# Pooling prefix sums on GpSimd, ahead of the rotary work, with one dependency name per channel group

## The chip, the cores and the metric

The kernel runs on 8 cores of one Trainium2 chip. Each core has its own program with the same instructions: 2048 prompt positions (16 tiles of 128 rows), one more prompt tile ahead of them for the sliding window, and 16 of the 128 sample sequences (one tile of 128 rows). No core talks to another. The metric is the device time of the slowest core in microseconds (us), lower is better; the median of three runs before the change is 1339.19 us (1338.57 to 1339.27).

## The reference, cut to what matters

One decoder layer, in two parts that the kernel calls phase A and phase B:

```python
h = RMSNorm(x);  [q | k | v | u] = h @ w_in
attn = sliding-window attention over rope(q), rope(k), v (8 heads, 2 kv heads, window 128, sinks)
# pooling of u: 512 channels in 4 groups g = 0..3, window w = 2, 4, 8, 16
for g, w in enumerate((2, 4, 8, 16)):
    win = sum of the last w positions of u[..., g*128:(g+1)*128]
    pooled_g = (win / min(pos + 1, w) - u) @ pool_w[g]
x += RMSNorm(concat(RMSNorm(attn), RMSNorm(pooled * pool_scale)) @ w_out)      # end of phase A
x += RMSNorm(relu(RMSNorm(x) @ w_up)^2 @ w_down);  x += sigmoid(gate) * (p @ w_ple)   # phase B
```

The change is in the pooling and in the order of the work of phase A. Phase B (from 641 us of the trace to its end) is not touched.

## The kernel before, in words

**Groups.** Phase A goes through five groups (`groups`, index `gi`): the prompt's tiles four at a time in groups 0 to 3 (group 0 has the extra tile too), and the sample tile alone as group 4. A group has two stages. The first projects the whole group (N = 512 columns): the q, k, u and v chunks of `w_in`, rotary on q and k, and the pooling input `rT`. The second goes tile by tile: S1 is attention, S2norm divides by the softmax's sums, S2pool multiplies `rT` by the pooling weights, S2stats and S2cat normalise, S2b transposes, S3 is the product with `w_out` ("mix", line 804) and S3add adds it to `xall`. S1 of tile `ti + 1` is issued between S2stats and S2b of tile `ti`.

**The next group's inputs.** While tile `ti` of a group is worked on, tile `ti` of the next group is normalised: A1a (squares and the power on GpSimd), A1s (VectorE writes `xn`), A1b (8 TensorE transposes at line 214, then a VectorE copy to `hT` at line 220). In the kernel before, A1b comes behind S3 for every tile.

**Who does what in the first stage.** TensorE runs `proj_chunk` (line 537: 8 matmuls accumulate one chunk in one PSUM bank): two q pairs and a k pair into banks 0 to 3 in turn, then u chunks of g = 0 to 3 into banks 4 to 7, then v. `rope_pair` (lines 516 to 522) is six VectorE operations for each pair. ScalarE copies each u chunk into its part of `ubuf` (line 693; line 689 for the 16 columns ahead of them in group 0). Then A3 does the pooling on VectorE: for group g it makes g + 1 additions (line 597), each over up to 527 columns and each on the result of the one before, alternating the scratch tiles `sA` and `sB`; then one scalar_tensor_tensor (line 605) divides by the window, takes `ubuf` off and writes `rT`. That is ten additions and four of the others in a prompt group. Group 0 has two more short operations for each g (lines 609, 612). In the sample group the additions were on GpSimd before as well (line 636).

**End of a group.** GpSimd saves what the next group needs: S3add of the last tile, then copies of the last block of `kT` and `vE`, and of the last 16 columns of `ubuf` through `sA` to its front (lines 860 to 865).

**What sets the order.** Nothing is planned: each engine runs its instructions in the order in which the program lists them. `Sched` adds a wait where an instruction reads or writes a name that an earlier one wrote or read; a name is a string, as "ubuf", "sA", "rT", or a tuple, as ("ps", 6) for a PSUM bank. Two instructions on one name wait for each other, whether they touch the same columns or not.

Of the kernel before, what the change touches and what calls it, by code (L numbers as in the profile page):

```python
# [9 lines left out]
AF = mybir.ActivationFunctionType  # L10
# [91 lines left out]
def build_nc():  # L102
# [224 lines left out]
    POOL(lambda e: e.memset(ubuf[:, :, 0:16], 0.0), w=["ubuf"])  # L327
    POOL(lambda e: e.memset(sA[:], 0.0), w=["sA"])
    POOL(lambda e: e.memset(sB[:], 0.0), w=["sB"])

# [253 lines left out]
    def A3(gi, tiles, real, ntr, sample, n):  # L584
        n = ntr * 128
        if not sample:
            for g in range(4):
                w_ = 2 << g
                cur = ubuf[:, g, :]
                cres = "ubuf"  # L590
                width = 16 + n
                step = 1
                bufs = [(sA, "sA"), (sB, "sB")]
                bi = 0
                while step < w_:
# [4 lines left out]
                    if step > 1:  # L600
                        pass
                    cur, cres = dstt, dres_
                    step *= 2
                    bi ^= 1
                DVE(lambda e, cur=cur, g=g, w_=w_, n=n: e.scalar_tensor_tensor(
                    out=rT[:, g, 0:n], in0=cur[:, 16:16 + n], scalar=1.0 / w_, in1=ubuf[:, g, 16:16 + n],
                    op0=ALU.mult, op1=ALU.subtract), r=[cres, "ubuf"], w=["rT"])
                if gi == 0:
                    DVE(lambda e, cur=cur, g=g: e.tensor_tensor(out=sA[:, 0:16] if cur is not sA else sB[:, 0:16],
                                                                in0=cur[:, 16:32], in1=invcnt_b[:, g, :], op=ALU.mult),  # L610
                        r=[cres, "invcnt_b"], w=["sA", "sB"])
                    DVE(lambda e, cur=cur, g=g: e.tensor_tensor(out=rT[:, g, 0:16],
                                                                in0=sA[:, 0:16] if cur is not sA else sB[:, 0:16],
                                                                in1=ubuf[:, g, 16:32], op=ALU.subtract),
                        r=["sA", "sB", "ubuf"], w=["rT"])
            if gi == 3:
                for g in range(4):
                    PE(lambda e, g=g, n=n: e.transpose(out=ps[0:15, 6, g * 128:(g + 1) * 128],
                                                       in_=ubuf[:, g, 16 + n - 15:16 + n], identity=ident_f[:]),
                       r=["ubuf", "ident_f"], w=[("ps", 6)])  # L620
                ACT(lambda e: e.activation(out=uo[0:15, :], in_=ps[0:15, 6, :], func=AF.Copy), r=[("ps", 6)], w=["tmpA"])
                DMA_SP(uout_p[:, :], uo[0:15, :], "d_uop", r=["tmpA"], w=["uout_p"])
        else:
            for g in range(4):
                POOL(lambda e, g=g: e.tensor_copy(out=us[:, g, :, 15:23],
                                                  in_=ubuf[:, g, 16:144].rearrange("c (b t) -> c b t", b=16)),
                     r=["ubuf"], w=["us"])
                w_ = 2 << g
                cur = us[:, g, :, :]
                cres = "us"  # L630
                step = 1
                bufs = [(usA, "sA"), (usB, "sB")]
                bi = 0
                while step < w_:
                    dstt, dres_ = bufs[bi]
                    POOL(lambda e, cur=cur, dstt=dstt, step=step: e.tensor_tensor(
                        out=dstt[:, :, step:23], in0=cur[:, :, step:23], in1=cur[:, :, 0:23 - step], op=ALU.add),
                        r=[cres], w=[dres_])
                    cur, cres = dstt, dres_
                    step *= 2  # L640
                    bi ^= 1
                DVE(lambda e, cur=cur, g=g, w_=w_: e.scalar_tensor_tensor(
                    out=rT[:, g, 0:128].rearrange("c (b t) -> c b t", b=16), in0=cur[:, :, 15:23], scalar=1.0 / w_,
                    in1=us[:, g, :, 15:23], op0=ALU.mult, op1=ALU.subtract), r=[cres, "us"], w=["rT"])
            for g in range(4):
                PE(lambda e, g=g: e.transpose(out=ps[:, 6, g * 128:(g + 1) * 128], in_=ubuf[:, g, 16:144],
                                              identity=ident_f[:]), r=["ubuf", "ident_f"], w=[("ps", 6)])
            ACT(lambda e: e.activation(out=uo[:], in_=ps[:, 6, :], func=AF.Copy), r=[("ps", 6)], w=["tmpA"])
            for b in range(16):
                DMA_SP(uout_s[b, 7:15, :], uo[b * 8:(b + 1) * 8, :], "d_uos", r=["tmpA"], w=[("uout_s", b)])  # L650

    A1(0)
    for gi, tiles in enumerate(groups):
# [7 lines left out]
        if gi == 0:  # L661
            kv_segs = [(0, 128, 0), (128, 512, 128)]
        else:
            kv_segs = [(128, ntr * 128, 128)]
        pair_i = 0
        for (ca, cb_, dest, di) in PAIRS:
            if dest == "q":
# [4 lines left out]
            for (sc0, sn, stc) in segs:  # L672
# [6 lines left out]
                else:  # L679
# [1 line left out]
                    if (gi == 3 and sc0 == 128) or sample:  # L681
                        f32off = (sn - 128)
                    rope_pair(bA, bA + 1, stc, sn, kT[:, 0, sc0:sc0 + sn], kT[:, 1, sc0:sc0 + sn], "kT", f32dst=f32off)
        for g in range(4):
            for (sc0, sn, _stc) in kv_segs:
                ub = 4 + g
                proj_chunk(ub, 6 + g, sc0, sn)
                if sc0 < 128:
                    ACT(lambda e, g=g, ub=ub: e.activation(out=ubuf[:, g, 0:16], in_=ps[:, ub, 112:128],
                                                           func=AF.Copy), r=[("ps", ub)], w=["ubuf"])  # L690
                else:
                    ucol = 16 + sc0 - 128
                    ACT(lambda e, g=g, sn=sn, ucol=ucol, ub=ub: e.activation(out=ubuf[:, g, ucol:ucol + sn],
                                                                             in_=ps[:, ub, 0:sn], func=AF.Copy),
                        r=[("ps", ub)], w=["ubuf"])
# [133 lines left out]
        for ti, t in enumerate(real):  # L829
            S2pool(ti)  # L830
            S2stats(ti)
            if pend is not None:
                S3add(*pend)
                pend = None
            nh = A1a(gi + 1, nxt[ti]) if ti < len(nxt) else None
            if ti + 1 < ntr:
                S1(ti + 1, real[ti + 1], hook=lambda rd, r, ti=ti: S2cat(ti) if (rd == 0 and r == 1) else None)
            else:
                S2cat(ti)
            S2b(ti, t)  # L840
# [12 lines left out]
            if ti == 0 and gi == 1:  # L853
                late_loads()
# [442 lines left out]
```

How the kernel before makes its waits and increments, by code:

```python
        def emit(engname, eng):  # L1149
            for op in S.ops:
                if op["eng"] != engname:
                    continue
                for (k, v) in op["waits"]:
                    eng.wait_ge(sems[k], v)
                if op["fn"] is None:
                    continue
                inst = op["fn"](eng)
                if op["sig"]:
                    inst.then_inc(sems[op["semkey"]], 16 if op["dma"] is not None else 1)
            if engname == "sp":
                for k, v in final_waits.items():
                    eng.wait_ge(sems[k], v)
```

## Time and profile before

| | before |
|---|---|
| time, median of 3 runs | 1339.19 us |
| the profiled execution's own time | 1338.16 us |
| its span on the slowest core (core 0) | 1336.6 us |
| span of the eight cores | 1328.5 to 1336.6 us |
| busy: TensorE, VectorE, ScalarE, GpSimd | 75%, 33%, 28%, 16% |

The profile has one row for an instruction or a run of equal ones: its start, its length, its engine and line, what it writes and reads, and in square brackets how long the engine sat idle ahead of it and which instruction released it. PE is TensorE, DVE VectorE, ACT ScalarE, POOL GpSimd. The first instructions' start is time zero. A first stage of a group begins with the first row of line 537 (71.12, 196.35, 302.27, 407.77 and 511.57 us for groups 0 to 4).

### The profile page before, as it was taken

Reading aid. Unit: us, or ns where it says so; the run is one execution under the profiler, and the core shown is the slowest. Engines: PE = TensorE matmul, PEld = TensorE weight load, DVE = VectorE, ACT = ScalarE, POOL = GpSimd, SP = SyncE. Lnnn points to the kernel's source line nnn. Section 1 sums busy time; section 2 is a strip of 40 time slices with the busy share of each in tenths; the row PEclk is TensorE's granted clock in tenths of the full one; section 3 lists DMA queues with packets and bytes.
Section 4 is the critical chain, followed back from the end, with each engine's and each line's share of the span. In section 5 each row is a group of like instructions: output and inputs, shape, how many; then the busy total and the mean of one; then the engine's idle time right before and its main releaser. Section 6 shows DMA issues by size and latency. Waiting matters only on the chain.

```text
span 1336.6 us, 16315 instructions; the slowest of 8 cores (1328.5 to 1336.6 us)
## 1 busy us (share of the span) xinstructions
PE 1006.5 (75%) x5588; PEld 507.7 (38%) x5588; DVE 444.3 (33%) x702; ACT 372.9 (28%) x712; POOL 217.5 (16%) x321
## 2 busy tenths in 40 slices
PE   0176758758767764696599879989799879997895
PEld 0043424324433433363244434444344434444552
DVE  0354436446445243000322243331432133413412
ACT  0213423332341431433232133310332124303212
POOL 3100320221231124000202011111012011201202
PEclk9996678668678576555699889999899889998997
DMA  8942272932432350200754323543135332553560
GB/s 169 243 114 33 39 106 32 91 46 32 48 48 28 43 64 10 35 1 1 178 197 153 111 95 98 166 154 120 38 134 189 118 127 87 205 163 126 179 251 32
DMA packets 47597, 137.12 MB, mean 103 GB/s; under 512 B 8045, under 2 KB 27373, under 8 KB 37228
## 3 DMA queue, kind: packets, MB, share of 16 engines
q1 hardware_dynamic: 19884, 108.29, 24.0%
q0 software_dynamic: 27632, 27.79, 16.5%
q8 instruction: 46, 0.75, 0.2%
q14 instruction: 35, 0.29, 0.1%
HBM read 154.39 MB, written 28.44 MB: 137 GB/s over the span
## 4 chain that ended last, share of the span: by engine, by line
PE 65%; DVE 12%; issue 8%; ACT 6%; DMA 5%; POOL 2%; SPq 1%; DVEq 0%; ACTq 0%; POOLq 0%
PE ps L1026 18%; PE ps L996 16%; PE ps L804 8%; PE ps L537 6%; PE ps L1070 5%; PE ps L453 3%; PE ps L447 3%; DMA ang<-pos 2%; PE ps L456 2%; PE ps L214 2%; DMA ring<-scr_up 2%; DVE catT L220 2%; DVE ffbuf L1043 2%; PE ps L488 2%; DVE sA L597 1%
## 5 line engine op out<-in xcount | busy, mean ns | idle before, releaser
L996 PE MATMUL ps<-hT,ring 128*128 128x512 bf16 (+2 forms) x1280 | 255.3, 360 | 39.9 <-ACT hr L1001 32.3
L1026 PE MATMUL ps<-ring,h1T 128*128 128x512 bf16 x1088 | 243.5, 387 | 0.9 <-DMA ring<-scr_dn 0.9
L996 PEld LDWEIGHTS ps<-hT,ring 128*128 128x128 bf16 x1280 | 127.8, 101 | 162.5 <-issue 57.5
L1026 PEld LDWEIGHTS ps<-ring,h1T 128*128 128x128 bf16 x1088 | 107.8, 99 | 133.6 <-issue 11.0
L1003 DVE TENSOR_TENSOR h1T<-hr 128x512 bf16<-128x512 bf16 (+2 forms) x160 | 86.3, 546 | 168.5 <-ACT hr L1001 168.3
L1001 ACT ACTIVATE hr<-ps 128x512 bf16<-128x512 f32 (+2 forms) x160 | 84.2, 532 | 180.6 <-PE ps L996 152.6
L804 PE MATMUL ps<-wo,catT 128*128 128x512 bf16 x272 | 100.2, 549 | 29.5 <-DVE catT L220 25.3
L203 POOL TENSOR_SCALAR stat<-stat 128x1 f32<-128x1 f32 (+1 forms) x86 | 19.0, 220 | 564.4 <-ACT junk L783 244.3
L537 PE MATMUL ps<-hT,wi 128*128 128x512 bf16 (+1 forms) x448 | 86.3, 358 | 24.3 <-DVE hT L220 16.2
L1035 DVE COPY ffbuf<-ps 128x512 f32<-128x512 f32 x34 | 23.5, 692 | 211.8 <-ACT junk L1033 211.8
L214 PE MATMUL ps<-ident_b,xn 128*128 128x128 bf16 x280 | 24.6, 239 | 77.9 <-POOL stat L203 55.8
L1092 POOL TENSOR_TENSOR xall<-xall,ffbuf 128x1024 f32<-128x1024 f32 x17 | 40.1, 2362 | 249.8 <-DVE ffbuf L1088 154.7
L1033 ACT ACTIVATE junk<-ps 128x512 bf16<-128x512 f32 x34 | 20.3, 597 | 205.6 <-PE ps L1026 204.5
L461 ACT ACTIVATE PT<-ps 128x512 bf16<-128x512 f32 x100 | 57.4, 593 | 56.9 <-PE ps L456 55.6
L804 PEld LDWEIGHTS ps<-wo,catT 128*128 128x128 bf16 x272 | 34.8, 132 | 91.0 <-issue 85.0
L537 PEld LDWEIGHTS ps<-hT,wi 128*128 128x128 bf16 x448 | 41.6, 105 | 67.9 <-issue 34.9
L1070 PE MATMUL ps<-wg,hT 128*128 128x512 bf16 x272 | 66.3, 388 | 0.0
L815 DVE SCALAR_TENSOR_TENSOR tmpA<-ps,stat,gtab 128x512 f32<-128x512 f32 x34 | 25.5, 750 | 116.7 <-POOL stat L205 114.5
L205 POOL TENSOR_TENSOR stat<-stat,neghalf 128x1 f32<-128x1 f32 (+1 forms) x86 | 59.0, 686 | 13.1 <-POOL stat L203 0.5
L810 ACT ACTIVATE junk<-ps 128x1024 bf16<-128x1024 f32 x17 | 17.4, 1023 | 153.7 <-PE ps L804 153.7
L447 PE MATMUL ps<-mbias,ident_b 128*128 128x512 bf16 x64 | 31.6, 493 | 33.8 <-ACT PT L461 25.5
L214 PEld LDWEIGHTS ps<-ident_b,xn 128*128 128x128 bf16 x280 | 20.4, 107 | 85.3 <-issue 80.5
(171 smaller groups left out, 1155.0 us busy)
## 6 DMA issues: line engine op xcount, KB each, us to landing
ring<-scr_up SPq DMA_DIRECT2D x40, 1024.0 KB, 5.7
ring<-scr_dn SPq DMA_DIRECT2D x40, 1024.0 KB, 5.3
xall<-xin SPq DMA_DIRECT2D x17, 512.0 KB, 21.0
y<-xall SPq DMA_DIRECT2D x17, 512.0 KB, 3.0
scr_up<-w_up POOLq DMA_DIRECT2D x8, 1024.0 KB, 14.5
scr_dn<-w_down POOLq DMA_DIRECT2D x8, 1024.0 KB, 12.2
wi<-w_in POOLq DMA_DIRECT2D x8, 352.0 KB, 24.7
wo<-w_out POOLq DMA_DIRECT2D x2, 1024.0 KB, 48.1
```

The costliest lines, as they stand in the source:

```text
L205: POOL(lambda e: e.tensor_tensor(out=out_ap, in0=out_ap, in1=neghalf[:, 0:n], op=ALU.pow), r=list(wres) + ["neghalf"], w=wres)
L214: last = e.transpose(out=bt[:, k * 128:(k + 1) * 128], in_=src_bf[:, k * 128:(k + 1) * 128], identity=ident_b[:])
L447: e.matmul(ps[:, sbk, :], lhsT=ident_b[:], rhs=pe_mask, start=True, stop=False, skip_group_check=True)
L461: ACT(lambda e, sbk=sbk, pt=pt: e.activation(out=pt, in_=ps[:, sbk, :], func=AF.Exp, scale=0.125), r=[("ps", sbk)], w=[("PT", set_i, r)])
L537: last = e.matmul(ps[:, bank, 0:n], lhsT=wi[:, k, chunk * 128:(chunk + 1) * 128], rhs=hT[:, k, c0:c0 + n], start=(k == 0), stop=(k == 7))
L804: last = e.matmul(ps[:, ob0 + n_, :], lhsT=catT[:, k, :], rhs=wo[:, k, n_ * 512:(n_ + 1) * 512], start=(k == 0), stop=(k == 7))
L996: last = e.matmul(ps[:, bank, 0:N], lhsT=buf[:, k, mi * 128:(mi + 1) * 128], rhs=hT2[:, k, 0:N], start=(k == 0), stop=(k == 7))
L1001: ACT(lambda e, bank=bank, hrt=hrt, N=N: e.activation(out=hrt[:, 0:N], in_=ps[:, bank, 0:N], func=AF.Relu), r=[("ps", bank)], w=[("hr", m ...
L1003: DVE(lambda e, m=m, hrt=hrt, N=N: e.tensor_tensor(out=h1T[:, m, 0:N], in0=hrt[:, 0:N], in1=hrt[:, 0:N], op=ALU.mult), r=[("hr", m % 2)], ...
L1026: last = e.matmul(ps[:, ti, :], lhsT=h1T[:, cb * 8 + ci, ti * 128:(ti + 1) * 128], rhs=buf[:, ci, :], start=(cb == 0 and ci == 0), stop=(c ...
L1070: e.matmul(ps[:, gb + n_, :], lhsT=hT3[:, k, ti * 128:(ti + 1) * 128], rhs=wg[:, k, n_ * 512:(n_ + 1) * 512], start=(k == 0), stop=False)
L1092: POOL(lambda e, t=t, thb=thb: e.tensor_tensor(out=xall[:, t, :], in0=xall[:, t, :], in1=thb, op=ALU.add), r=[("ff", ti), ("x", t)], w=[(" ...
```

## The change

Five edits, all in phase A:

1. The ten additions of A3 in prompt groups go from VectorE to GpSimd, and the channel groups are taken in the order 2, 3, 0, 1. The scalar_tensor_tensor stays on VectorE.
2. The name "ubuf" becomes four, ("ubuf", 0) to ("ubuf", 3), so that the pooling of a channel group waits for its own columns. What touches all of `ubuf` (the copies at a group's end, the transposes) names all four.
3. The u chunks come first in the projection, in the order 2, 3, 0, 1, ahead of q and k.
4. A3 is issued right behind them, so ahead of the q and k chunks and of `rope_pair`, in the sample group too.
5. In the last tile of a group, A1b of the next group's last tile comes ahead of S3.

```diff
     def A3(gi, tiles, real, ntr, sample, n):
...
-            for g in range(4):
+            for g in (2, 3, 0, 1):
                 w_ = 2 << g
                 cur = ubuf[:, g, :]
-                cres = "ubuf"
+                cres = ("ubuf", g)
...
                 while step < w_:
                     dstt, dres_ = bufs[bi]
-                    DVE(lambda e, cur=cur, dstt=dstt, step=step, width=width: e.tensor_tensor(
+                    POOL(lambda e, cur=cur, dstt=dstt, step=step, width=width: e.tensor_tensor(
                         out=dstt[:, step:width], in0=cur[:, step:width], in1=cur[:, 0:width - step], op=ALU.add),
                         r=[cres], w=[dres_])
...
                 DVE(lambda e, cur=cur, g=g, w_=w_, n=n: e.scalar_tensor_tensor(
                     out=rT[:, g, 0:n], in0=cur[:, 16:16 + n], scalar=1.0 / w_, in1=ubuf[:, g, 16:16 + n],
-                    op0=ALU.mult, op1=ALU.subtract), r=[cres, "ubuf"], w=["rT"])
+                    op0=ALU.mult, op1=ALU.subtract), r=[cres, ("ubuf", g)], w=["rT"])
...
+        for g in (2, 3, 0, 1):
+            for (sc0, sn, _stc) in kv_segs:
+                ub = 4 + g
+                proj_chunk(ub, 6 + g, sc0, sn)
+                if sc0 < 128:
+                    ACT(... ubuf[:, g, 0:16] <- ps[:, ub, 112:128] ..., w=[("ubuf", g)])
+                else:
+                    ACT(... ubuf[:, g, ucol:ucol + sn] <- ps[:, ub, 0:sn] ..., w=[("ubuf", g)])
+        A3(gi, tiles, real, ntr, sample, ntr * 128)
         pair_i = 0
         for (ca, cb_, dest, di) in PAIRS:
...
-        for g in range(4):
-            for (sc0, sn, _stc) in kv_segs:
...
-        A3(gi, tiles, real, ntr, sample, ntr * 128)
...
             if ti + 1 < ntr:
                 S2norm(ti + 1)
+            if nh is not None and ti + 1 == ntr:
+                A1b(nh)
+                nh = None
             S3(ti, t)
...
             POOL(lambda e: e.tensor_copy(out=ubuf[:, :, 0:16], in_=sA[:, 0:64].rearrange("c (g t) -> c g t", g=4)),
-                 r=["sA"], w=["ubuf"])
+                 r=["sA"], w=UB)
```

`UB` is the list of the four names.

## Rows read from the trace of the kernel before

**Rows 1.** The page's chain that ended last, shares of the span by line.

```profile
PE ps L1026 18%; PE ps L996 16%; PE ps L804 8%; PE ps L537 6%; PE ps L1070 5%; PE ps L453 3%; PE ps L447 3%; DMA ang<-pos 2%; PE ps L456 2%; PE ps L214 2%; DMA ring<-scr_up 2%; DVE catT L220 2%; DVE ffbuf L1043 2%; PE ps L488 2%; DVE sA L597 1%
```

**Rows 2.** Timeline (start, length, instruction, idle before), last tile of group 0.

```profile
182.47 1.01 PE L214 MATMUL ps<-ident_b,cat 128*128 128x128 bf16 x8 [7.50 <-ACT cat L791]
...
184.73 0.74 DVE L571 TENSOR_SCALAR xn<-xall,stat 128x1024 bf16<-128x1024 f32 x1
...
184.96 6.08 PE L804 MATMUL ps<-wo,catT 128*128 128x512 bf16 x16 [1.48 <-DVE catT L220]
...
193.47 1.61 DVE L815 SCALAR_TENSOR_TENSOR tmpA<-ps,stat,gtab 128x512 f32<-128x512 f32 x2 [8.00 <-POOL stat L205]
196.35 19.11 PE L537 MATMUL ps<-hT,wi 128*128 128x512 bf16 x80 [4.87 <-DVE hT L220]
...
198.45 0.24 POOL L865 COPY ubuf<-sA 128x64 f32<-128x64 f32 x1
```

**Rows 3.** Timeline, first stage of group 1 up to its first S2pool.

```profile
205.16 0.68 DVE L516 TENSOR_TENSOR rt<-ps,cosT 128x512 f32<-128x512 f32 x1
...
209.14 0.68 DVE L516 TENSOR_TENSOR rt<-ps,cosT 128x512 f32<-128x512 f32 x1
...
215.62 0.60 ACT L693 ACTIVATE ubuf<-ps 128x512 f32<-128x512 f32 x1 [1.18 <-PE ps L537]
...
217.66 0.38 PE L447 MATMUL ps<-mbias,ident_b 128*128 128x512 bf16 x1
...
226.63 0.69 DVE L605 SCALAR_TENSOR_TENSOR rT<-sB,ubuf 128x512 bf16<-128x512 f32 x1
...
227.47 0.58 PE L773 MATMUL ps<-pw,rT 128*128 128x128 bf16 x4 [2.50 <-DVE stat L500]
```

**Rows 4.** Timeline, group 0: projection, first attention, first S2pool.

```profile
71.12 9.33 PE L537 MATMUL ps<-hT,wi 128*128 128x512 bf16 x48 [1.55 <-DVE hT L220]
...
93.08 2.33 PE L537 MATMUL ps<-hT,wi 128*128 128x512 bf16 x16 [0.72 <-ACT ubuf L689]
...
100.55 0.17 DVE L609 TENSOR_TENSOR sB<-sA,invcnt_b 128x16 f32<-128x16 f32 x1 [0.17 <-DVE rT L605]
...
101.66 0.38 PE L447 MATMUL ps<-mbias,ident_b 128*128 128x512 bf16 x1 [0.52 <-ACT vE L708]
...
112.51 0.58 PE L773 MATMUL ps<-pw,rT 128*128 128x128 bf16 x4 [3.54 <-DVE stat L500]
```

**Rows 5.** Timeline, group 3: projection, first attention, first S2pool.

```profile
407.77 19.43 PE L537 MATMUL ps<-hT,wi 128*128 128x512 bf16 x80 [4.86 <-DVE hT L220]
...
439.42 0.59 PE L447 MATMUL ps<-mbias,ident_b 128*128 128x512 bf16 x1 [7.58 <-DVE vf L713]
...
445.00 0.62 PE L773 MATMUL ps<-pw,rT 128*128 128x128 bf16 x4
```

**Rows 6.** Timeline, first stage of the sample group.

```profile
515.90 2.35 POOL L821 TENSOR_TENSOR xall<-xall,tmpA 128x1024 f32<-128x1024 f32 x1 [1.92 <-DVE tmpA L815]
...
516.66 1.73 DVE L520 TENSOR_TENSOR qT<-rt 128x128 bf16<-128x128 f32 x1
...
521.98 0.36 POOL L625 COPY us<-ubuf 128x128 f32<-128x128 f32 x1
...
526.88 0.77 POOL L636 TENSOR_TENSOR sA<-us 128x352 f32<-128x352 f32 x1
...
527.79 0.74 POOL L636 TENSOR_TENSOR sB<-sA 128x336 f32<-128x336 f32 x1
...
533.63 1.77 POOL L191 DMA_DIRECT2D rt<-sk_ab  x3
```

**Rows 7.** Groups by form (count, busy, mean ns, idle before), 0 to 640 us.

```profile
L821 POOL TENSOR_TENSOR xall<-xall,tmpA 128x1024 f32<-128x1024 f32 x17 | 39.8, 2344 | 11.7 <-DVE tmpA L815 10.8 <-ACT junk L564 0.6 <-DVE kq L380 0.2
...
L597 DVE TENSOR_TENSOR sA<-ubuf 128x527 f32<-128x527 f32 x16 | 11.3, 706 | 19.4 <-ACT ubuf L693 18.5
...
L636 POOL TENSOR_TENSOR sA<-us 128x352 f32<-128x352 f32 x4 | 3.1, 772 | 0.6
```

More of the change, by code:

```diff
@@ L326, in build_nc @@
     POOL(lambda e: e.memset(vE[:], 1.0), w=["vE"])
-    POOL(lambda e: e.memset(ubuf[:, :, 0:16], 0.0), w=["ubuf"])
+    UB = [("ubuf", g_) for g_ in range(4)]
+    POOL(lambda e: e.memset(ubuf[:, :, 0:16], 0.0), w=UB)
     POOL(lambda e: e.memset(sA[:], 0.0), w=["sA"])
@@ L614, in A3 @@
                                                                 in1=ubuf[:, g, 16:32], op=ALU.subtract),
-                        r=["sA", "sB", "ubuf"], w=["rT"])
+                        r=["sA", "sB", ("ubuf", g)], w=["rT"])
             if gi == 3:
@@ L619, in A3 @@
                                                        in_=ubuf[:, g, 16 + n - 15:16 + n], identity=ident_f[:]),
-                       r=["ubuf", "ident_f"], w=[("ps", 6)])
+                       r=UB + ["ident_f"], w=[("ps", 6)])
                 ACT(lambda e: e.activation(out=uo[0:15, :], in_=ps[0:15, 6, :], func=AF.Copy), r=[("ps", 6)], w=["tmpA"])
@@ L626, in A3 @@
                                                   in_=ubuf[:, g, 16:144].rearrange("c (b t) -> c b t", b=16)),
-                     r=["ubuf"], w=["us"])
+                     r=[("ubuf", g)], w=["us"])
                 w_ = 2 << g
@@ L646, in A3 @@
                 PE(lambda e, g=g: e.transpose(out=ps[:, 6, g * 128:(g + 1) * 128], in_=ubuf[:, g, 16:144],
-                                              identity=ident_f[:]), r=["ubuf", "ident_f"], w=[("ps", 6)])
+                                              identity=ident_f[:]), r=UB + ["ident_f"], w=[("ps", 6)])
             ACT(lambda e: e.activation(out=uo[:], in_=ps[:, 6, :], func=AF.Copy), r=[("ps", 6)], w=["tmpA"])
@@ L664, in build_nc @@
             kv_segs = [(128, ntr * 128, 128)]
+        for g in (2, 3, 0, 1):
[3 more added lines that the diff above has]
+                if sc0 < 128:
+                    ACT(lambda e, g=g, ub=ub: e.activation(out=ubuf[:, g, 0:16], in_=ps[:, ub, 112:128],
+                                                           func=AF.Copy), r=[("ps", ub)], w=[("ubuf", g)])
+                else:
+                    ucol = 16 + sc0 - 128
+                    ACT(lambda e, g=g, sn=sn, ucol=ucol, ub=ub: e.activation(out=ubuf[:, g, ucol:ucol + sn],
+                                                                             in_=ps[:, ub, 0:sn], func=AF.Copy),
+                        r=[("ps", ub)], w=[("ubuf", g)])
+        A3(gi, tiles, real, ntr, sample, ntr * 128)
         pair_i = 0
@@ L683, in build_nc @@
                     rope_pair(bA, bA + 1, stc, sn, kT[:, 0, sc0:sc0 + sn], kT[:, 1, sc0:sc0 + sn], "kT", f32dst=f32off)
-        for g in range(4):
-            for (sc0, sn, _stc) in kv_segs:
[L686 to L695, printed above, removed]
-        A3(gi, tiles, real, ntr, sample, ntr * 128)
         for vi, t in enumerate(tiles):
@@ L863, in build_nc @@
             POOL(lambda e, n=n: e.tensor_copy(out=sA[:, 0:64].rearrange("c (g t) -> c g t", g=4),
-                                              in_=ubuf[:, :, n:n + 16]), r=["ubuf"], w=["sA"])
+                                              in_=ubuf[:, :, n:n + 16]), r=UB, w=["sA"])
             POOL(lambda e: e.tensor_copy(out=ubuf[:, :, 0:16], in_=sA[:, 0:64].rearrange("c (g t) -> c g t", g=4)),
-                 r=["sA"], w=["ubuf"])
+                 r=["sA"], w=UB)
     issue_conv(16)
```

2 lines of the change are left out of this document (removed).

## Prediction

> **What bounds the kernel now.** I read the chain of waits on the page first: its largest shares are TensorE lines, most of them (1026, 996, 1070) in phase B, which the change does not touch; VectorE's prefix sums are 1% of it [rows 1]. So at most a few places of phase A can move, and the question is what releases TensorE there. Next I read the timeline at the border between two groups. After the last mix TensorE sits idle 4.87 us until VectorE has copied `hT`, because that copy stands behind the scaling of the mix (line 815) on VectorE [rows 2]. Then the timeline to the first attention: it starts at 217.66 without a wait worth naming, so TensorE's own projections set it, and the first S2pool at 227.47 waits 2.50 us until VectorE is through with the pooling and gets to line 500 [rows 3]. In group 0 that wait is 3.54 us [rows 4]; in group 3 TensorE loses 7.58 us to a copy (line 713) that stands behind the pooling on VectorE [rows 5]. These are what the change can win: VectorE is late with the pooling, not early.
>
> **The change part by part.** *A1b ahead of S3.* The transposes wait for `xn` (ends 185.47), take 1.01 us as the eight of line 214 do at that point, and the mix follows at 186.75 instead of 184.96, ending at 192.83 [rows 2]; 0.14 us stand for a handover between engines, as between two dependent additions (527.65 to 527.79) [rows 6]. `hT` is ready long before that, so the projection starts at 192.9 instead of 196.35: 3.4 us won at each of three borders. It also finds TensorE at work, where the projection of before began after an idle stretch. Among the projection's 80 matmuls, 19.11 us, the slow ones are the first, behind the idle time [rows 2]; I take up to 2 us more for that.
>
> *What the additions cost on GpSimd.* The trace has no GpSimd addition over 527 columns. It has one over 352 (0.772 us) and one over 1024 (2.344 us), and one between them in width can hardly be shorter or longer than these: bounds 0.77 and 2.34 [rows 7]. The two lie on a line of 2.34 ns a column, which gives 1.18 us; I take that. On VectorE it was 0.706. With the handover, 1.32 us each; ten in a group, 13.2 us, all in one chain, since a group's next addition reads the last one and the scratch tiles are shared.
>
> The Trainium skill speaks against this edit: "GPSIMD Engine Reference", section 3 (Performance versus the Vector engine), has a two-input fp32 addition 1.96 times as slow there as on VectorE. By that the addition would be 1.38 us and the sum below 8 us higher; the rows of this trace, 1.18 against 0.706, give 1.7, and the measurement decides.
>
> *How long the pooling takes.* Channel group 2: three additions, 3.96, and VectorE's line 605 (0.69 [rows 3]) with its handover, because group 3 writes `sA` next, which that instruction reads: 4.79. Group 3: four additions, 5.28. Group 0: one, 1.32, and here line 605 of group 3 runs at the same time. Both read two operands in SBUF. A VectorE operation of that sort took 1.73 us on 128 columns while GpSimd's S3add ran, and ended with it [rows 6], so one holds up the other, and I add 0.69. Then line 605 of group 0 ahead of group 1 (0.83), two additions (2.64) and the last line 605 (0.69). Together 16.2 us; without the collision, 15.5.
>
> *When it starts.* ScalarE's copy into ("ubuf", 2) must wait for GpSimd's last boundary copy (line 865), which names all four. That ends at 198.69 now, and at 200.48 with the mix 1.79 later [rows 2]. With the copy (0.60 [rows 3]) GpSimd starts at 201.4, and VectorE's last line 605 ends at 217.6. The four names gain little, therefore: TensorE has the first u chunk far earlier, but the name is not free.
>
> *What is queued behind it.* VectorE takes its instructions in order, as line 713 behind the pooling showed [rows 5]. A3 is now listed ahead of `rope_pair`, so its four waiting instructions stand in front of all rotary work. Who waits for that: TensorE, since the k pair uses banks 0 and 1, which rotary must have read, and attention needs `kT`. A rotary pair takes 3.98 us (205.16 to 209.14 [rows 3]), three of them 11.94; they start at 217.6 and end at 229.55. The k pair is projected while the second q pair is rotated, and v after it, so neither is late. Attention starts at 229.7 instead of 217.66: 12.0 us later. What TensorE won at the border is idle time now. Against that, S2pool no longer waits: minus 2.5. **Groups 1 and 2: +9.5 us each** (the second border is taken as the first).
>
> *Group 0.* No A1b gain. u chunks come first, at 3.05 us each (2.33 and 0.72 idle [rows 4]) and the same 2 more for the first, behind idle time. GpSimd starts at about 77.2. The chain goes as above but each line 605 is followed by two short VectorE operations (0.17 each and as much in gaps, 0.7 [rows 4]), on which the next additions wait: 5.5 + 6.8 + 2.9 + 4.1 = 19.3, until 96.5. Rotary of two q pairs and a short and a long k pair (3.98 each, some 1.6 for the short one) ends at 110; the long k chunk can be projected only when the second q pair has been read (at 103), on an idle TensorE, which puts it at 112. Attention: 112 instead of 101.66. Less the 3.54 of S2pool: **+6.8**.
>
> *Group 3.* S2pool comes 37.2 us after the projection's start, against 31.1 in group 1 [rows 2, 3, 5]; the 6.1 between them are mostly line 713's wait, which goes, since that copy now follows rotary. GpSimd's `kf` and its transposes come late instead; no row shows that on the path, and I put it at 0.7, under the 0.77 of a 352-column addition. 9.5 − 6.1 + 0.7: **+4.1**.
>
> *Sample group.* GpSimd's part runs from 521.98 to 533.63, when the state keys' DMAs are issued, behind which TensorE waits. It can now start right behind S3add (518.25) and ends at 530.1. But rotary is behind it on VectorE, `kf` behind rotary on GpSimd, and the DMAs behind `kf`. No row has that stretch by itself; between S3add's start (515.90) and 521.98 rotary, the projection of k and of u, and `kf` all ran, so it takes between nothing and 6.1. I take 4.9, near the upper end since only u is gone from it: 535.0. **+1.4**, with −3.5 and +2.6 as ends [rows 6].
>
> *What is free.* Splitting the names costs no instruction. Line 618's transposes in group 3 now hold TensorE until ScalarE has copied all of u, some 3 us; that is inside the idle time ahead of the k pair. The conversion DMAs that S1 issues on GpSimd move behind the additions by some 10 us and are not due before phase B.
>
> The sum: 6.8 + 19.0 + 4.1 + 1.4 = 31.3 us. The profiled execution took 1338.16 us, with 1.6 us around its span, so 1369.5; the runs' median lies 1.0 higher: **1370 us**.
>
> **The rivals.** *The chain is hidden and the early start comes through (faster).* If the additions were short, rotary would wait for nothing and TensorE would set the pace: 3.4 and 2 won at each border, the S2pool waits (2.5 twice, 3.5 in group 0), and the 8.6 of group 3: 16.2 + 8.5 + 8.6 = 33 us, 1305. For it speaks that each of these waits is real. It decides at the addition's length: each 0.1 us on it is 1 us in each of four groups, so 31 us are gone at 1.18 − 0.78 = 0.40 us, half of what the 352 columns took [rows 7]. Chance 0.03, and as much for a standstill between.
>
> *GpSimd is faster than the line says.* At 0.77, the lower bound, the forecast loses 4.1 us a group: 1354. Against it: 50% more columns for the same time. Chance 0.07.
>
> *The ports cost more.* If most additions met a VectorE or GpSimd instruction in the way (above, 128 columns took 1.73 us where 512 take 0.69), three more a group, each for the length of one addition, would be 14 us: 1384; the upper bound of 2.34 would be 46: 1416. Against it: VectorE has nothing to do in that stretch but wait. Chance 0.09.
>
> *The names do what they say.* If ScalarE's copies were free at once, GpSimd would still have S3add and its copies ahead of the additions in its own queue, so the time is the forecast's; no case of its own.
>
> **How the numbers follow.** Forecast 0.78, range of its own 1360 to 1380 (0.1 us on the addition is 4 us; the wait-free starts may be off by 1 us a group). To hold 8 in 10 with the bounds: 1355 to 1387. About 0.2%, 2.7 us, is what a measurement of this kernel can tell from no change; faster 0.03, within it 0.03, slower 0.94.
>
> **What would show it.** In the timeline of the changed kernel: ten GpSimd additions of about 1.2 us in a chain of 16 us behind line 865; VectorE's first line 516 some 25 us behind the mix; TensorE idle for over 10 us ahead of the k pair, released by line 519; S2pool without a wait. The forecast is wrong if rotary starts ahead of the last line 605, or if the additions take under 0.5 us.

## The result and the profile after

The changed kernel takes 1371.86 us (median of 8 runs, 1368.58 to 1373.6) against 1339.28 for the kernel before in the same sessions: ratio 1.0236, 95% interval 1.0223 to 1.0249. It is slower by 32.6 us. The forecast was 1370. The profiled execution took 1369.03 us itself, its span on the slowest core (now core 6) is 1367.5; the cores lie between 1360.8 and 1367.5. Rows of the changed kernel are shown from core 0, because those of the kernel before are from core 0.

The page of the changed kernel (core 6), its busy times and its chain of waits (answers to [rows 1]):

```profile
PE 1013.4 (74%) x5588; PEld 512.3 (37%) x5588; DVE 415.4 (30%) x662; ACT 371.9 (27%) x712; POOL 261.5 (19%) x361
...
PE ps L1028 18%; PE ps L998 16%; PE ps L803 7%; PE ps L1072 5%; PE ps L538 3%; PE ps L448 2%; PE ps L454 2%; DMA ang<-pos 2%; PE ps L457 2%; PE ps L489 2%; PE ps L214 2%; POOL sA L598 2%; DVE ffbuf L1045 2%; DVE catT L220 1%; DVE hT L954 1%
```

GpSimd's additions (now line 598) stand in the chain with 2%, where VectorE's had 1%, and the projection (line 538) has lost half of its share: it is done early and then waits. VectorE's share of busy time fell from 33% to 30%, which bought nothing.

The timeline, border of groups 0 and 1 and first stage of group 1 (answers to [rows 2, 3]):

```profile
182.44 1.01 PE L214 MATMUL ps<-ident_b,cat 128*128 128x128 bf16 x8 [7.50 <-ACT cat L790]
185.59 1.01 PE L214 MATMUL ps<-ident_b,xn 128*128 128x128 bf16 x8 [2.14 <-DVE xn L572]
186.40 5.27 PE L803 MATMUL ps<-wo,catT 128*128 128x512 bf16 x16
191.51 13.98 PE L538 MATMUL ps<-hT,wi 128*128 128x512 bf16 x64
199.39 2.06 ACT L673 ACTIVATE ubuf<-ps 128x512 f32<-128x512 f32 x4 [6.51 <-POOL ubuf L867]
200.13 1.06 POOL L598 TENSOR_TENSOR sA<-ubuf 128x527 f32<-128x527 f32 x1 [0.89 <-ACT ubuf L673]
201.34 1.06 POOL L598 TENSOR_TENSOR sB<-sA 128x526 f32<-128x526 f32 x1
209.76 1.06 POOL L598 TENSOR_TENSOR sA<-ubuf 128x527 f32<-128x527 f32 x1 [0.20 <-POOL sB L598]
209.81 1.57 DVE L604 SCALAR_TENSOR_TENSOR rT<-sB,ubuf 128x512 bf16<-128x512 f32 x1 [5.40 <-POOL sB L598]
214.82 0.69 DVE L604 SCALAR_TENSOR_TENSOR rT<-sB,ubuf 128x512 bf16<-128x512 f32 x1 [2.52 <-POOL sB L598]
215.43 0.68 DVE L517 TENSOR_TENSOR rt<-ps,cosT 128x512 f32<-128x512 f32 x1
218.25 6.37 PE L538 MATMUL ps<-hT,wi 128*128 128x512 bf16 x16 [12.77 <-DVE rt L520]
226.96 3.31 PE L703 MATMUL ps<-wi,hT 128*128 128x128 bf16 x32 [2.34 <-DVE rt L520]
230.07 0.63 PE L448 MATMUL ps<-mbias,ident_b 128*128 128x512 bf16 x1
236.89 0.62 PE L772 MATMUL ps<-pw,rT 128*128 128x128 bf16 x4
```

Read it from top to bottom. The first row stands where it stood before (182.47 [rows 2]), so the times of the two traces can be compared from here. The projection follows the mix without a gap: the 4.87 us of [rows 2] are gone. ScalarE sits idle for 6.51 us until GpSimd's boundary copy (line 867) lets it write `ubuf`. The additions run from 200.13 to 214.72, the last line 604 ends at 215.51, and rotary (line 517) starts at that moment, though its q chunks have all been ready since 205.5, when the projection's 64 matmuls end. TensorE stands idle for 12.77 us and is released by line 520. Attention starts at 230.07, against 217.66 before, and S2pool no longer waits.

Groups 0 and 3 and the sample group (answers to [rows 4 to 6]):

```profile
66.78 1.01 PE L538 MATMUL ps<-hT,wi 128*128 128x128 bf16 x8 [1.55 <-DVE hT L220]
...
90.22 0.69 DVE L517 TENSOR_TENSOR rt<-ps,cosT 128x512 f32<-128x512 f32 x1
...
106.43 0.38 PE L448 MATMUL ps<-mbias,ident_b 128*128 128x512 bf16 x1 [1.08 <-DVE kT L523]
112.29 0.62 PE L772 MATMUL ps<-pw,rT 128*128 128x128 bf16 x4
...
469.42 0.62 PE L772 MATMUL ps<-pw,rT 128*128 128x128 bf16 x4
...
539.55 2.35 POOL L820 TENSOR_TENSOR xall<-xall,tmpA 128x1024 f32<-128x1024 f32 x1 [1.92 <-DVE tmpA L814]
...
559.30 1.74 POOL L191 DMA_DIRECT2D rt<-sk_ab  x3
...
563.57 0.39 PE L419 MATMUL ps<-ident_b,rt 128*128 128x128 bf16 x2 [3.43 <-DMA rt<-sk_ab]
```

A group by form, first 660 us (answers to [rows 7]; count, busy, mean ns, idle before):

```profile
L598 POOL TENSOR_TENSOR sB<-sA 128x520 f32<-128x520 f32 x4 | 5.1, 1278 | 0.6
```

The table has intervals of core 0, each from one profiled execution: group 0 from its first projection to its first S2pool, groups 1 to 3 from first S2pool to first S2pool, the sample group from group 3's first S2pool to the sample's first attention. The row with the mean of the eight cores is from the same two executions: within one of them the cores lie up to 2.6 us apart in groups 0 and 1 and the sample group, and within 0.2 us in groups 2 and 3, so a difference of 1 or 2 us on one core says little in the former. The rows below these belong to the next section.

| us | group 0 | 1 | 2 | 3 | sample |
|---|---|---|---|---|---|
| before | 41.39 | 114.96 | 105.87 | 111.66 | 109.58 |
| after | 45.51 | 124.60 | 115.93 | 116.60 | 108.35 |
| difference (predicted) | +4.1 (+6.8) | +9.6 (+9.5) | +10.1 (+9.5) | +4.9 (+4.1) | −1.2 (+1.4) |
| difference, mean of the eight cores | +4.6 | +8.3 | +10.0 | +5.0 | +1.0 |
| edit 5 alone | 41.56 | 108.68 | 99.10 | 104.60 | 108.63 |
| edit 5 and u first | 44.80 | 111.37 | 102.44 | 108.01 | 108.80 |
| all but GpSimd | 43.61 | 118.85 | 111.01 | 110.83 | 109.40 |
| GpSimd alone | 45.66 | 118.38 | 109.37 | 114.92 | 108.34 |
| pooling behind rotary | 45.23 | 111.59 | 102.68 | 111.60 | 107.35 |
| own tiles | 39.29 | 113.13 | 104.63 | 105.54 | 110.98 |
| one name | 56.72 | 124.67 | 115.98 | 115.87 | 109.20 |

### The profile page after: what moved, and what is told of

It reads as the page before. It is cut to its first block, busy times and chain, and to the rows that moved or that the text cites. A ratio compares the mean times of both kernels' runs of the same rounds, so it can differ in the third digit from the quotient of the medians.

```text
span 1367.5 us, 16351 instructions; the slowest of 8 cores (1360.8 to 1367.5 us)
## 1 busy us (share of the span) xinstructions
PE 1013.4 (74%) x5588; PEld 512.3 (37%) x5588; DVE 415.4 (30%) x662; ACT 371.9 (27%) x712; POOL 261.5 (19%) x361
## 3 DMA queue, kind: packets, MB, share of 16 engines
q0 software_dynamic: 27632, 27.79, 14.6%
## 4 chain that ended last, share of the span: by engine, by line
PE 61%; DVE 11%; issue 10%; ACT 6%; POOL 6%; DMA 4%; SPq 1%; DVEq 0%; POOLq 0%; ACTq 0%
PE ps L1028 18%; PE ps L998 16%; PE ps L803 7%; PE ps L1072 5%; PE ps L538 3%; PE ps L448 2%; PE ps L454 2%; DMA ang<-pos 2%; PE ps L457 2%; PE ps L489 2%; PE ps L214 2%; POOL sA L598 2%; DVE ffbuf L1045 2%; DVE catT L220 1%; DVE hT L954 1%
## 5 line engine op out<-in xcount | busy, mean ns | idle before, releaser
L998 PE MATMUL ps<-hT,ring 128*128 128x512 bf16 (+2 forms) x1280 | 255.5, 361 | 39.5 <-ACT hr L1003 32.6
L538 PE MATMUL ps<-hT,wi 128*128 128x512 bf16 (+1 forms) x448 | 93.8, 374 | 61.9 <-DVE rt L520 55.9
L803 PE MATMUL ps<-wo,catT 128*128 128x512 bf16 x272 | 96.0, 530 | 24.7 <-DVE catT L220 20.9
L448 PE MATMUL ps<-mbias,ident_b 128*128 128x512 bf16 x64 | 31.6, 494 | 29.4 <-ACT PT L462 28.2
```

The source lines that it names most:

```text
L448: e.matmul(ps[:, sbk, :], lhsT=ident_b[:], rhs=pe_mask, start=True, stop=False, skip_group_check=True)
L538: last = e.matmul(ps[:, bank, 0:n], lhsT=wi[:, k, chunk * 128:(chunk + 1) * 128], rhs=hT[:, k, c0:c0 + n], start=(k == 0), stop=(k == 7))
L803: last = e.matmul(ps[:, ob0 + n_, :], lhsT=catT[:, k, :], rhs=wo[:, k, n_ * 512:(n_ + 1) * 512], start=(k == 0), stop=(k == 7))
L998: last = e.matmul(ps[:, bank, 0:N], lhsT=buf[:, k, mi * 128:(mi + 1) * 128], rhs=hT2[:, k, 0:N], start=(k == 0), stop=(k == 7))
```

## The experiments

The theory: GpSimd's chain, with VectorE's waiting line 604 in front of rotary in VectorE's queue, keeps attention late; edit 5 gains something by itself and nothing here. The rivals: the order of the projection alone does it; the additions' length is of no weight; the shared name is what is waited for.

**Edit 5 alone**, on the kernel before.

```diff
+            if nh is not None and ti + 1 == ntr:
+                A1b(nh)
+                nh = None
             S3(ti, t)
```

> The kernel before with edit 5 alone (A1b of the next group's last tile ahead of S3). If TensorE's wait for hT at a border is real and nothing else sets the pace there, each of three borders gives 3.4 us of waiting and some 2 us of slow first matmuls: 16 us, 1323 us. If the early start is lost again to VectorE (rotary and pooling set the pace even in the old order), no change: 1337 to 1341 us.

Measured 1318.41 us, ratio 0.9852 (0.9829 to 0.9875). The timeline, border and first stage of group 1:

```profile
178.40 1.01 PE L214 MATMUL ps<-ident_b,cat 128*128 128x128 bf16 x8 [7.50 <-ACT cat L791]
...
187.65 17.43 PE L537 MATMUL ps<-hT,wi 128*128 128x512 bf16 x79
...
217.08 0.59 PE L773 MATMUL ps<-pw,rT 128*128 128x128 bf16 x4 [2.51 <-DVE stat L500]
```

The projection starts right behind the mix and takes 17.43 us instead of 19.11 [rows 2]: both gains that the prediction gave to this edit are there. The first is larger than forecast: from the transposes of `cat` to the projection it is 9.25 us instead of 13.88 [rows 2], 4.6 less, where 3.4 was predicted. Each of groups 1 to 3 is 6.3 to 7.1 us shorter. S2pool still waits its 2.5.

**The change without edit 5**: the same three lines taken out.

```diff
-            if nh is not None and ti + 1 == ntr:
-                A1b(nh)
-                nh = None
             S3(ti, t)
```

> The changed kernel without edit 5 (A1b behind S3 again). Alone on the kernel before, edit 5 gave 21 us. By the queue theory it gives nothing here: the mix ends 1.8 us earlier without it, GpSimd's chain then starts about 1 us earlier at each of three borders, and TensorE's late start is covered: 1369 us (1366 to 1374). If edit 5's gain is in the changed kernel too (rival): 1393 us.

Measured 1372.39 us, ratio 1.0232 (1.0214 to 1.025), against 1.0236 with it. An edit worth 1.48%, 20 us, in the kernel before is worth nothing in the changed one. Timeline, group 1:

```profile
187.63 1.01 PE L214 MATMUL ps<-ident_b,cat 128*128 128x128 bf16 x8 [7.50 <-ACT cat L790]
...
201.34 15.66 PE L538 MATMUL ps<-hT,wi 128*128 128x512 bf16 x64 [4.87 <-DVE hT L220]
...
205.51 1.06 POOL L598 TENSOR_TENSOR sA<-ubuf 128x527 f32<-128x527 f32 x1 [1.84 <-ACT ubuf L673]
```

The gap of 4.87 us is back, but GpSimd's first addition comes 17.9 us after the transposes of `cat`, and with edit 5 it comes 17.7 us after them (200.13 − 182.44). The chain starts hardly earlier for edit 5, as the boundary copy then holds it.

**The additions back on VectorE**, all else as changed.

```diff
-                    POOL(lambda e, cur=cur, dstt=dstt, step=step, width=width: e.tensor_tensor(
+                    DVE(lambda e, cur=cur, dstt=dstt, step=step, width=width: e.tensor_tensor(
```

> The changed kernel with the ten additions back on VectorE, all else as changed, so the pooling still stands ahead of rotary on VectorE. By the queue theory the pooling takes 10 x 0.81 + 4 x 0.79 = 11.3 us instead of the 15.4 us measured, rotary starts 4 to 5 us earlier in each of four groups, and most of the loss stays: about 1354 us. If the slower engine is the loss (rival), the loss goes altogether: 1339 us or less.

Measured 1344.6 us, ratio 1.0048 (1.0029 to 1.0066), between the two expectations. Timeline, group 1:

```profile
200.56 0.71 DVE L598 TENSOR_TENSOR sA<-ubuf 128x527 f32<-128x527 f32 x1 [4.46 <-ACT ubuf L673]
...
211.55 0.68 DVE L517 TENSOR_TENSOR rt<-ps,cosT 128x512 f32<-128x512 f32 x1
214.37 5.12 PE L538 MATMUL ps<-hT,wi 128*128 128x512 bf16 x16 [8.42 <-DVE rt L520]
...
222.34 2.18 PE L703 MATMUL ps<-wi,hT 128*128 128x128 bf16 x32 [2.86 <-DVE rt L520]
```

The same pooling takes 11.1 us (to 211.63) instead of 15.4, and TensorE's wait shrinks from 12.77 to 8.42. The expectation missed a part of the gain: here the k pair took 5.12 instead of 6.37 and v 2.18 instead of 3.31, 2.4 us less, and as much in group 3. In group 2, behind a wait of 8.95 us, they took 6.56 and 3.14, and nothing was gained; it is so on all eight cores (see the clock, last section).

**The pooling behind rotary**, additions on GpSimd: the call of A3 moved back.

```diff
-        A3(gi, tiles, real, ntr, sample, ntr * 128)
         pair_i = 0
...
+        A3(gi, tiles, real, ntr, sample, ntr * 128)
         for vi, t in enumerate(tiles):
```

> The changed kernel with A3 issued behind rotary instead of ahead of it; the additions stay on GpSimd. By the queue theory rotary starts with the first q pair, attention some 15 us earlier; the pooling then ends about 12 us after rotary (only channel group 2's additions are done by then, the rest waits for shared scratch tiles), so S2pool waits about as in the kernel before: 1332 to 1342 us. If the slower engine is the loss (rival), 1365 us or more.

Measured 1335.55 us, ratio 0.9971 (0.9958 to 0.9983), by the ratios 35.5 us less than the change. Timeline, group 1:

```profile
215.68 1.06 POOL L598 TENSOR_TENSOR sA<-ubuf 128x527 f32<-128x527 f32 x1 [10.73 <-DVE rT L604]
...
226.67 0.58 PE L772 MATMUL ps<-pw,rT 128*128 128x128 bf16 x4 [3.48 <-DVE stat L501]
```

So with the additions on GpSimd the place in VectorE's queue decides; how much of it is the place and how much the engine, the part on the prediction adds up. Now GpSimd is the one that waits (10.73 us, for VectorE to get to line 604 and free `sA`), and S2pool waits again, 3.48.

**Own tiles**: GpSimd writes each group's last sum into space of its own (that of the softmax weights, free at the time), so that it waits for no line 604, and only those four steps (`late`) stand behind rotary.

```diff
+                    if step * 2 >= w_:
+                        dstt = PT[:, g // 2, (g % 2) * 2:(g % 2) * 2 + 2, :].rearrange("k a q -> k (a q)").bitcast(F32)
...
+        while late:
+            late.pop(0)()
         for vi, t in enumerate(tiles):
```

> As the changed kernel, but the last addition of each channel group writes to a place of its own (the space of PT, idle then), and the four line-604 steps stand behind rotary on VectorE; so GpSimd runs all ten additions without VectorE, and rotary waits for none. By the queue theory: group 0 gains 3 us, groups 1 and 2 6 us each, group 3 9 us, sample 1 us on the kernel before: about 1314 us. If GpSimd's additions cost by themselves or by contention with rotary's two-input steps, 1335 us or more.

Measured 1332.92 us, ratio 0.9949 (0.9931 to 0.9968): a miss by 19 us. Timeline, group 1:

```profile
203.68 1.33 POOL L606 TENSOR_TENSOR sB<-sA 128x526 f32<-128x526 f32 x1
204.19 1.37 DVE L523 TENSOR_TENSOR qT<-rt 128x512 bf16<-128x512 f32 x1
...
213.63 3.57 PE L719 MATMUL ps<-wi,hT 128*128 128x128 bf16 x32 [5.77 <-DVE rt L520]
```

TensorE waits for no step of the pooling any more, yet two costs that the expectation left out remain. The rotary steps that read two operands in SBUF and GpSimd's additions hold each other up: 1.37 instead of 0.68 us, and 1.33 instead of 1.06. And TensorE has no u chunks left to project while rotary runs: 5.77 us of idle time ahead of v. The second weighs more, it seems: u first with the pooling all on VectorE, below, is no faster (0.9931).

**Each GpSimd addition twice** (the second writes the same values).

```diff
                         r=[cres], w=[dres_])
+                    POOL(lambda e, cur=cur, dstt=dstt, step=step, width=width: e.tensor_tensor(
+                        out=dstt[:, step:width], in0=cur[:, step:width], in1=cur[:, 0:width - step], op=ALU.add),
+                        r=[cres], w=[dres_])
```

> The changed kernel with each of GpSimd's 40 additions issued twice (the second writes the same values again). By the queue theory each costs its 1.06 us and 0.14 us of handover in full: 40 x 1.2 = 48 us, 1420 us. If there is cover for GpSimd's chain, or only its end counts, less than 24 us: under 1396 us.

Measured 1411.69 us, ratio 1.0525 (1.0504 to 1.0546). By the ratios forty more additions cost 38.7 us, 0.97 each, of the 1.21 from one start to the next (200.13 to 201.34). Timeline, group 1:

```profile
250.26 5.28 PE L538 MATMUL ps<-hT,wi 128*128 128x512 bf16 x16 [25.13 <-DVE rt L520]
```

TensorE's wait grows by 12.4 us for ten additions of 1.21, so the chain is on the path in full there; a part is given back behind it by the clock (last section).

**One name for `ubuf`**.

```diff
-    UB = [("ubuf", g_) for g_ in range(4)]
+    UB = ["ubuf"]
```

(and "ubuf" for each of the four).

> The changed kernel with one name for ubuf again. GpSimd then waits for all four copies of ScalarE: in groups 1 to 3 these come back to back (2.06 us), so 1.5 us later each; in group 0 they come as the projection goes, 9 us later: 13 us, 1385 us. If the names gain nothing (rival): 1372 us.

Measured 1378.55 us, ratio 1.0277 (1.0257 to 1.0297). The names do gain, some 6 us. By the table all of it is in group 0, 11.2 us on core 0 and 8.8 on the mean of the eight; the two profiled executions lie 9.3 us apart, more than the medians. Timeline, group 0 and then group 1:

```profile
65.89 1.01 PE L538 MATMUL ps<-hT,wi 128*128 128x128 bf16 x8 [1.55 <-DVE hT L220]
...
80.64 1.06 POOL L598 TENSOR_TENSOR sA<-ubuf 128x527 f32<-128x527 f32 x1 [26.03 <-ACT ubuf L673]
...
230.20 5.40 PE L538 MATMUL ps<-hT,wi 128*128 128x512 bf16 x16 [14.72 <-DVE rt L520]
...
238.18 2.18 PE L703 MATMUL ps<-wi,hT 128*128 128x128 bf16 x32 [2.57 <-DVE rt L520]
```

The first addition of group 0 comes 14.8 us behind the projection's start; with four names it came at 72.00, 5.2 us behind. In group 1 the wait is longer too, 14.72 us instead of 12.77, as expected. It does not show in the time, because the k pair and v take 2.1 us less than in the changed kernel (5.40 for 6.37, 2.18 for 3.31).

**Edit 5 and the u chunks first**, the pooling on VectorE behind rotary.

```diff
+        for g in (2, 3, 0, 1):
+            for (sc0, sn, _stc) in kv_segs:
+                ub = 4 + g
+                proj_chunk(ub, 6 + g, sc0, sn)
...
         pair_i = 0
...
-        for g in range(4):
-            for (sc0, sn, _stc) in kv_segs:
...
```

> Edit 5 alone (1318 us) with the u chunks first in the projection; the pooling on VectorE and behind rotary as before. If having u first costs by itself, because u is what TensorE works on while rotary runs, v then waits for rotary's last reads of banks 0 and 1, and attention and S2pool come some 4 us later a group: about 1335 us. If only the place of the pooling in VectorE's queue matters (rival): 1318 us.

Measured 1332.11 us, ratio 0.9931 (0.991 to 0.9951): 0.8% over edit 5 alone. Timeline, group 1:

```profile
212.84 2.90 PE L704 MATMUL ps<-wi,hT 128*128 128x128 bf16 x32 [3.40 <-DVE rt L519]
```

In the old order the u chunks filled TensorE while rotary worked on the last pair; in the new one v waits 3.40 us for it.

**GpSimd alone**: the additions moved, nothing else.

```diff
-                    DVE(lambda e, cur=cur, dstt=dstt, step=step, width=width: e.tensor_tensor(
+                    POOL(lambda e, cur=cur, dstt=dstt, step=step, width=width: e.tensor_tensor(
```

> The kernel before with the ten additions on GpSimd and nothing else changed: the pooling stays behind rotary, u last. The chain then takes 16 us instead of 11 behind the last u chunk; rotary is not held up, but S2pool, which waited 2.5 us for it already, waits some 5 us longer in each of four groups: 1358 us. If the engine costs only where rotary queues behind it (rival): 1339 to 1343 us.

Measured 1354.68 us, ratio 1.0105 (1.0083 to 1.0126). Timeline, group 1:

```profile
233.38 0.59 PE L773 MATMUL ps<-pw,rT 128*128 128x128 bf16 x4 [6.71 <-DVE stat L500]
```

Behind rotary too the chain is on the path: S2pool's wait grows from 2.50 [rows 3] to 6.71.

**Two versions built on what this showed.** The first has edit 5, the four names, the pooling as before on VectorE behind rotary, and the copy of [rows 5] on ScalarE. The second also stages the pooling state's output in `attn_f` instead of `tmpA`.

```diff
-                DVE(lambda e, vb=vb: e.tensor_copy(out=vf[:], in_=ps[:, vb, 0:128]), r=[("ps", vb)], w=["vf"])
+                ACT(lambda e, vb=vb: e.activation(out=vf[:], in_=ps[:, vb, 0:128], func=AF.Copy), r=[("ps", vb)], w=["vf"])
...
-    uo = tmpA[:, 0:512]
+    uo = attn_f[:]
```

> A version meant to beat both: edit 5 alone, plus one name per channel group with the pooling left on VectorE behind rotary, plus the copy of line 713 on ScalarE. VectorE then starts pooling when rotary ends instead of waiting for the last u copy: 4 us in group 0, 2 us each in groups 1 and 2; in group 3 the 7.6 us behind line 713 shrink to the 4.1 us that ScalarE waits for a DMA out of tmpA: 12 us below edit 5 alone, 1306 us. If S2pool's wait is not what counts: 1316 to 1320 us.

> As b1, and the pooling state's output is staged in attn_f instead of tmpA, so that ScalarE does not wait for that DMA ahead of the key output's copy. If the DMA wait is next in line in group 3: 3 us below b1, 1303 us; if not: as b1.

Measured 1304.77 us, ratio 0.9719 (0.97 to 0.9738), and 1298.93 us, ratio 0.9688 (0.9664 to 0.9713). Both beat the kernel before and the changed one; between the two the intervals overlap. Against edit 5 alone the first gains 1.3% (0.9852 to 0.9719), some 18 us where 12 were expected; which of its edits gives what no run shows. Timeline, group 3, of the first (core 6):

```profile
404.18 0.59 ACT L550 ACTIVATE tmpA<-ps 128x64 f32<-128x64 f32 x2 [2.65 <-DMA uout_p<-tmpA]
...
406.83 0.58 PE L448 MATMUL ps<-mbias,ident_b 128*128 128x512 bf16 x1 [4.07 <-ACT PT L462]
```

and of the second (core 6 too, whose mean granted clock is the same in both, 0.846 and 0.847):

```profile
397.52 0.59 ACT L550 ACTIVATE tmpA<-ps 128x64 f32<-128x64 f32 x2
...
400.16 0.38 PE L448 MATMUL ps<-mbias,ident_b 128*128 128x512 bf16 x1 [1.31 <-ACT PT L462]
```

The wait of 7.58 us [rows 5] had a second one under it, ScalarE's for a DMA that still read `tmpA`. With that gone TensorE's wait is 1.31 instead of 4.07, and group 3 on core 6 takes 95.27 us instead of 98.89; groups 1 and 2 differ there by 0.5 and 0.1.

## Why the prediction was right, point by point

*The place.* Rotary starts with the end of the last line 604, the k pair is released by line 520, TensorE's wait is 12.77 us, attention is 12.4 us later (predicted 12.0), S2pool does not wait: as forecast. The runs show it as a cause: with the pooling behind rotary the time is 35.5 us lower, all that the change had cost and more, and twice the additions cost 38.7. But place and engine act together. With the additions on VectorE the place costs 1.17% (0.9931 to 1.0048), with them on GpSimd 2.65% (0.9971 to 1.0236); the engine costs 0.40% behind rotary (0.9931 to 0.9971) and 1.88% ahead of it. Both together cost 3.05%, about twice what they cost one by one. (The 0.9931 is a run without the four names, so 1.17 and 0.40 hold what the names and the order of the channel groups do as well.)

*The parts.* One after the other, by ratios: edit 5 −1.48%, u first +0.79 (0.9931 − 0.9852), pooling ahead of rotary, on VectorE, with the names and the order of the channel groups +1.17 (1.0048 − 0.9931), GpSimd +1.88 (1.0236 − 1.0048); together +2.36%, 31.6 us. The parts depend on their order: edit 5 is worth 1.48% at first and nothing at last. That its gain turns into idle time was the prediction's step, and the run without it shows it.

*The addition.* 1.06 us, not 1.18; with its handover 1.21, not 1.32. The chain to the end of line 604 takes 15.4 us (200.13 to 215.51), not 16.2. The collision is there: in groups 1 and 2 line 604 takes 1.57 instead of 0.69, 0.88 more, where 0.69 had been put in.

*"The k pair is projected while the second q pair is rotated, and v after it, so neither is late."* This was wrong. TensorE, after its wait, takes 6.37 us for the k pair, so VectorE waits 0.65 for it; and v needs banks 0 and 1, which rotary's third pair holds until line 520 has read them, so v starts at 226.96 and its 3.31 us end the stage, not rotary (228.21). From the last line 604 to attention it is 14.6 us (215.51 to 230.07), where the prediction had 12.1 (217.6 to 229.7). The k pair's 6.37 us are the lower clock: the 64 matmuls ahead of the wait took 13.98, 3.5 for 16. Where the clock came back sooner, in the run with each addition twice, the same stretch took 13.0 (247.52 to 260.54), so about 1.5 of the 2.5 us is the clock, and the rest goes with the banks; the prediction had a term for neither. The shorter chain, with a start 1.3 us earlier, and this longer tail cancel; +9.5 came out as +9.6 and +10.1 (+8.3 and +10.0 on the mean of the cores) because two errors of about 2 us have opposite signs. That the sum is so close is in this part luck; the wait and its place were not.

*Group 0*, +4.1 (+4.6 on the mean of the cores) instead of +6.8. Rotary starts 23.4 us behind the projection's start (66.78 to 90.22), predicted 25.4: the first addition comes 0.9 us earlier than forecast, and the rest is again the shorter additions; attention is then 9.1 us later than before, predicted 10.3; the rest, 1.5, is behind it: from attention to S2pool 5.86 us, against 10.85 [rows 4], a gain of 5.0 where only the wait of 3.54 was counted.

*Group 3*, +4.9 instead of +4.1: within what the forecast left open. The wait of 7.58 us for line 713's copy is gone, as forecast: attention starts at 462.51 without one.

*Sample group*, −1.2 on core 0 instead of +1.4, but +1.0 on the mean of the cores. GpSimd's side came out: from S3add to the issue of the state keys' DMAs 19.75 us (539.55 to 559.30) against 17.73 [rows 6], +2.0, predicted +1.4. The same 2.0 stand on every core. What differs from core to core is how long after their issue TensorE transposes the keys: 4.2 to 6.7 us in either kernel, 5.2 on the mean before and 5.1 after. Core 0 had 6.65 before (533.63 to 540.28) and 4.27 after (559.30 to 563.57); without these 2.4 us less it would be 1.1 us longer too.

*The sum.* The intervals of the table add up to +27.5 of the +31.3 predicted on core 0, and to +28.9 on the mean of the cores; the execution without its start (span less the first projection's start) is 29.2 us longer on core 0 and 30.9 on the mean. So some 2 us lie behind the sample's first attention, where nothing was changed and no term was given. For these, and for the 1.7 that are left of the 32.6, no run was made; the cores' spans alone differ by 6.7 us in this execution.

*The rivals.* The standstill and the gain needed a hidden chain; the addition is 1.06, not under 0.40. The rival of a faster GpSimd, 0.77, had a point: 0.12 of its 0.41 us are there. Of the ports, one collision a group came in groups 1 to 3 and none in group 0, as forecast, not four. The names gain time in group 0, and the forecast had that in its start at 77.2; in group 1 they shorten the wait by 1.95 us, and the clock takes that back.

## What to carry to other kernels

Moving work to an idle engine helps only if nothing that waits for it stands in front of other work in an in-order queue: follow the consumer's queue, not the producer's busy share. Even then the longer chain must end before its result is due: with GpSimd alone the rotary work stood ahead of the waiting steps, and S2pool's longer wait still cost 1.05%. An edit that fills a gap (here the transposes ahead of the mix, −1.5% by itself) can be lost completely in a bundle, so time the parts alone. And a wait that is removed may have another under it, as the staging buffer's DMA under the copy.

## What the runs showed of the hardware

*GpSimd against VectorE.* Additions over 524 to 527 fp32 columns take 1.06 us on GpSimd where nothing collides, against 0.71 on VectorE: 1.5 times as long, in every run. The Trainium skill ("GPSIMD Engine Reference", section 3, Performance versus the Vector engine) has 1.96 for 2048 columns; the measurement decides here. The addition over 520 columns, shifted by 8, is the shortest of these and takes longest, 1.28 us each of four times. It is the shift and not the width: in group 0 of the kernel with own tiles, 512 columns take 1.04 us shifted by 1, 2 or 4, and 1.26 shifted by 8. Why, no run tells.

*Two engines on one port.* A VectorE operation with two operands in SBUF and a GpSimd addition hold each other up: 1.57 against 0.69 us, 1.37 against 0.68, and an addition of 1.33 against 1.06. The Trainium skill says so ("SBUF — State Buffer", "Who interferes with whom": of a VectorE instruction with two SBUF inputs and a GpSimd instruction that reads SBUF, the later one blocks), and the trace agrees: line 604 starts 0.05 us behind the addition at 209.76, and ends 0.56 behind its end. In group 3 of the changed kernel the order was the other one, and so it was the addition that took longer, 1.58 instead of 1.06:

```profile
441.65 0.69 DVE L604 SCALAR_TENSOR_TENSOR rT<-sB,ubuf 128x512 bf16<-128x512 f32 x1 [5.14 <-POOL sB L598]
...
441.68 1.58 POOL L598 TENSOR_TENSOR sA<-ubuf 128x527 f32<-128x527 f32 x1
```

*The clock.* The windows of the first stage of group 1 on core 0, of the changed kernel (length, busy time and count of PE, PEld, DVE, ACT and POOL, then the granted clock, 1.00 for 2.4 GHz and 0.50 for 1.2 GHz, and the DMA's share and GB/s):

```profile
191.50:205.50 14.00, 13.98 (x65) 6.14 (x63) 2.19 (x3) 3.18 (x6) 8.09 (x11) 1.00 0.00 0
205.50:218.20 12.70, 0.00 (x0) 0.00 (x0) 5.53 (x8) 0.00 (x0) 7.64 (x8) 0.69 0.16 22
218.20:224.60 6.40, 6.35 (x16) 2.14 (x16) 5.57 (x9) 0.00 (x0) 0.00 (x0) 0.56 0.74 120
226.90:230.30 3.40, 3.34 (x33) 3.17 (x33) 1.21 (x2) 0.84 (x3) 0.00 (x0) 0.56 0.00 0
```

and of the one with each addition twice:

```profile
250.20:255.60 5.40, 5.28 (x16) 1.88 (x16) 5.09 (x9) 0.00 (x0) 0.00 (x0) 0.68 1.08 119
258.20:260.50 2.30, 2.11 (x32) 1.81 (x32) 1.17 (x2) 0.84 (x3) 0.00 (x0) 1.00 0.08 13
```

Behind the idle stretch the clock is near its lower level in the first, at 0.56 for the k pair and for v. In the second it is 0.68 for the k pair and back at 2.4 GHz for v, behind a wait of 25.13 us, twice as long, and v takes 2.1 us instead of 3.3. What a wait costs is thus not its length alone. The other runs say the same: the k pair and v were fast (5.0 to 5.6 us and 2.18) behind waits of 4.93 and 8.42 us (additions on VectorE, groups 3 and 1), 14.72 (one name) and 25.13, and slow (6.3 to 6.6 and 3.1 to 3.4) behind 8.95 (additions on VectorE, group 2), 9.12 and 12.77 (the change, groups 3 and 1), on all eight cores alike. What decides between the two no run shows. With each addition twice the k pair and v take 2.2, 2.0 and 2.0 us less than in the changed kernel in groups 1, 2 and 3. That is 6.2 of the 9.7 us by which the doubled additions fell short (38.7 instead of 40 times 1.21); the rest is open.
